# First layer's mixing of a two-layer decoder step: rescaling, convolution taps and order of the streamed chunks

**Trace summary.** How to read it: one execution, slowest core, us unless ns; L and a number is a source line. 1 busy time by engine, 2 the same in 40 slices (tenths; PEclk the granted TensorE clock), 3 DMA queues, 4 the chain that set the end, 5 groups by cost and what they waited for, 6 DMA issues and landing times.

```text
span 1229.9 us, 16521 instructions; the slowest of 8 cores (1206.7 to 1229.9 us)
## 1 busy us (share of the span) xinstructions
PE 1029.8 (84%) x6269; PEld 838.6 (68%) x6269; DVE 624.3 (51%) x1064; ACT 605.5 (49%) x1120; POOL 748.7 (61%) x568
## 2 busy tenths in 40 slices
PE   3977875899977799999999999688888888789865
PEld 2976764789954598999999998585444485322232
DVE  3598698352363452433232123943674576435564
ACT  3622335356445455555555437335558446334554
POOL 3784346049720015878778877456975536867797
PEclk9888787898987799888888988899697778789988
DMA  8752330245510014565554564336793406479973
GB/s 271 238 158 90 105 115 18 71 165 162 170 44 1 1 44 136 178 225 158 169 166 161 173 220 155 103 121 214 237 259 100 178 3 205 122 261 313 296 267 130
DMA packets 55959, 190.66 MB, mean 155 GB/s; under 512 B 8390, under 2 KB 11782, under 8 KB 55240
## 3 DMA queue, kind: packets, MB, share of 16 engines
q1 hardware_dynamic: 52808, 183.00, 46.7%
q0 software_dynamic: 288, 4.72, 1.2%
q10 hardware_dynamic: 2784, 1.89, 0.6%
HBM read 186.51 MB, written 3.07 MB: 154 GB/s over the span
## 4 chain that ended last, share of the span: by engine, by line
PE 51%; DVE 10%; POOL 7%; ACT 6%; DMA 4%; issue 2%; POOLq 0%; ACTq 0%; DVEq 0%
PE bank L601 12%; PE bank L602 12%; PE bank L603 12%; POOL w_lo L589 7%; DMA w_raw<-in_stream 4%; PE bank L1024 2%; PE bank L1009 2%; ACT w_hi L1307 1%; PE bank L1010 1%; PE bank L958 1%; DVE x_sel L2389 1%; ACT km L1307 1%; PE bank L899 1%; PE bank L909 1%; PE bank L1223 1%
## 5 line engine op out<-in xcount | busy, mean ns | idle before, releaser
L589 POOL TENSOR_TENSOR w_lo<-w_raw,w_hi 128x512 fp32r<-128x512 f32 x562 | 746.5, 1359 | 461.4 <-ACT w_hi L1307 461.1
L1307 ACT ACTIVATE w_hi<-w_raw 128x1024 fp32r<-128x1024 f32 x295 | 307.6, 1051 | 226.9 <-DMA w_raw<-in_stream 112.2
L601 PE MATMUL bank<-h_hi,w_hi 128*128 128x258 f32 x1032 | 313.9, 304 | 46.2 <-POOL w_lo L589 20.5
L602 PE MATMUL bank<-h_lo,w_hi 128*128 128x258 f32 x1032 | 309.3, 300 | 0.0
L603 PE MATMUL bank<-h_hi,w_lo 128*128 128x258 f32 x1032 | 308.6, 299 | 0.0
L601 PEld LDWEIGHTS bank<-h_hi,w_hi 128*128 128x128 f32 x1032 | 216.2, 209 | 52.0 <-DVE zt L1924 20.0
L603 PEld LDWEIGHTS bank<-h_hi,w_lo 128*128 128x128 f32 x1032 | 217.4, 211 | 0.0
L602 PEld LDWEIGHTS bank<-h_lo,w_hi 128*128 128x128 f32 x1032 | 217.3, 211 | 0.1
L1940 DVE SCALAR_TENSOR_TENSOR yconv<-u_ext,vecs,yconv 128x256 f32<-128x256 f32 x124 | 97.2, 832 | 0.6
L1924 DVE TENSOR_TENSOR zt<-bank,rstd 128x258 f32<-128x258 f32 x86 | 35.7, 421 | 107.5 <-PE bank L603 103.6
L1009 PE MATMUL bank<-w_hi,h_halves 128*97 128x512 f32 (+1 forms) x113 | 56.2, 498 | 16.6 <-POOL w_lo L589 12.1
(11 more groups left out here) (444 smaller groups left out, 1820.1 us busy)
## 6 DMA issues: line engine op xcount, KB each, us to landing
w_raw<-in_stream SPq DMA_DIRECT2D x331, 512.0 KB, 4.4
tab<-in_tab SPq DMA_DIRECT2D x1, 1734.0 KB, 22.8
xT<-in_x SPq DMA_DIRECT2D x1, 1032.0 KB, 6.8
uk<-in_uk SPq DMA_DIRECT2D x2, 512.0 KB, 7.6
uv<-in_uv SPq DMA_DIRECT2D x2, 512.0 KB, 9.0
out_ret_p<-ret_stage ACTq DMA_DIRECT2D x2, 512.0 KB, 6.9
uk_t<-in_ukt SPq DMA_DIRECT2D x2, 512.0 KB, 7.1
out_ckv_o<-ckvT ACTq DMA_DIRECT2D x2, 258.0 KB, 4.4
```

Source lines behind the costliest of these rows:

```text
L589: ins = pool.tensor_tensor(w_lo[n % RAW][:, half], w_raw[n % RAW][:, half], w_hi[SPLIT_NO[n] % HIGH][:, half].bitcast(F32), ALU.subtract)
L601: a = mm(out, w[0], rhs[0], start=first, stop=False)
L602: mm(out, w[0], rhs[1], start=False, stop=False)
L1307: return A(out, in_, ACT.Copy, **kw)
```

**Timings so far.**

| | us |
|---|---|
| median of 3 runs | 1237.26 |
| lowest and highest | 1234.19 and 1255.85 |
| span of the profiled execution (slowest core, 4) | 1229.9 |
| median span of cores 0 to 3, of cores 4 to 7 | 1211.0, 1226.5 |
| TensorE products busy | 1029.8 (84%) |
| VectorE, ScalarE, POOL busy | 624.3 (51%), 605.5 (49%), 748.7 (61%) |

**Task.**

```python
h = rms_norm(x, g_mix)                       # over D_MODEL = 1024
z = h @ w_in                                 # glu | rq rk rv rg | q_a kv_a k_r | gates a b c
# A: convolution
u = a * sigmoid(gate)                        # glu
y = silu(layer_norm(causal_dwconv(u_ext, w_dw, b_dw)))   # width 31, 512 channels
y_a = y @ w_conv_out
# B: retention, 4 heads, DK 128, DV 256
o = head_group_norm(retention(rope(rq), rope(rk), rv))
y_b = (o * silu(rg)) @ w_ret_out
# C: latent attention, 8 heads of 64 + 32
qm = rms_norm(rope(rms_norm(q_a) @ w_uq)); km = rms_norm([c_kv @ w_uk, k_pe]); y_c = attend(...) @ w_mla_out
x = x + (sig(g_a) * y_a + sig(g_b) * y_b + sig(g_c) * y_c) @ w_out
x = x + SwiGLU(rms_norm(x)); x = x + sigmoid(rms_norm(x) @ w_ple_gate) * (p @ w_ple_proj)
```

**Change tried.** All of it is in the first layer, but for the counter: `chunk_free` becomes four counters, one for each bank. The squares of x are summed first, and h is made already normalised (root, times x and gain in PSUM, split in high and low part), so that no chunk is multiplied by rstd: ScalarE and VectorE read the banks themselves. The taps of two channel tiles are summed in bank 7 of PSUM, and ScalarE copies them out with the bias; tiles 0 and 1 stand among q k and v, tiles 2 and 3 among rg, gate_b and the latents. Retention stands among the chunks of rg, the group norm among gate_b, the convolution's LayerNorm among ret_out, query rotation and head norms among uq and gate_a, and conv_out, now behind ret_out and gate_a, among the attention. `u_ext`, `yconv` and the sampled state lie in the memory of the cache pages, so the gather is issued by POOL ahead of the low parts of gate_a's fifth chunk, behind waits for their last readers. The diff, cut to its core:

```diff
-WIDE = [("glu", 8, 8), ("qk", 8, 8), ("v", 8, 8), ("rg", 8, 8), ("gate_a", 8, 8), ("conv_out", 4, 8),
-        ("gate_b", 8, 8), ("ret_out", 8, 8), ("kvq", 6, 6), ("uq", 3, 8), ("gate_c", 8, 8), ("mla_out", 4, 8),
+WIDE = [("glu", 8, 8), ("qk", 8, 8), ("v", 8, 8), ("rg", 8, 8), ("gate_b", 8, 8), ("kvq", 6, 6), ("ret_out", 8, 8),
+        ("uq_0", 1, 3), ("gate_a_0", 1, 1), ("uq_1", 1, 3), ("gate_a_1", 1, 1), ("uq_2", 1, 2), ("gate_a_2", 6, 6),
+        ("conv_out", 4, 8), ("gate_c", 8, 8), ("mla_out", 4, 8),
         ("w_out", 8, 8), ("ffn_in", 2 * FT, 2 * FT), ("ffn_out", FT, 8), ("ple_gate", 8, 8), ("ple_proj", 2, 8)]
...
-        yconv = at_offset("yconv", CT * T, off_mix, F32, [CT, T])
+        o = names["cache"][0]
+        u_ext = at_offset("u_ext", CT * 288, o, F32, [CT, 288]); o += CT * 288 * 4
+        yconv = at_offset("yconv", CT * T, o, F32, [CT, T]); o += -(-CT * T * 4 // 32) * 32
+        state = at_offset("state", HR * DV, o, F32, [HR, DV]); o += HR * DV * 4
+        v_smp0 = at_offset("v_smp0", 1024, o, F32, [1024]); o += 4096
+        assert o <= names["cache"][0] + NT * KV * 4
...
-            pool.wait_ge(rows_ready.s, 1)
-            gather(0)
             for n in POOL_LOWS:
+                if n == B0[0]["gate_a_2"] + 2:
+
+                    pool.wait_ge(rows_ready.s, 1)
+                    pool.wait_ge(conv_split.s, conv_split.at(0, 1))
+                    pool.wait_ge(conv_stored.s, conv_stored.at(0, 32))
+                    pool.wait_ge(st_stored.s, st_stored.at(0, DMA))
+                    gather(0)
...
-                chunks("glu", range(2), h, lambda k: pe.wait_ge(h_low.s, h_low.at(l, k + 1)))
-                token_sums(l, 0)
-                chunks("glu", range(2, 8), h)
+                def after(stage):
+                    return lambda k: freed(pe, C[stage] + k)
+
+                pe.wait_ge(x_sq.s, x_sq.at(l, KT + 1))
+                mm(bank[4][:, 0:T], ones, et[:, 0, :], start=True, stop=True).then_inc(x_sum.s, 1)
+                chunks("glu", range(8), h, lambda k: pe.wait_ge(h_low.s, h_low.at(l, k + 1)))
...
+                chunks("v", range(6), h)
+                turn_v(0, zt)
+                chunks("v", range(6, 8), h)
+                chunks("rg", (0,), h)
+                turn_v(1, et)
...
+                pe.wait_ge(k_copied.s, k_copied.at(l, 1))
+                ret_scores(0)
+                ret_scores(1)
+                chunks("rg", (3,), h)
+                ret_values(0)
+                chunks("rg", (4,), h)
+                ret_values(1)
+                ret_scores(2)
+                chunks("rg", (5,), h)
+                ret_values(2)
+                ret_scores(3)
+                chunks("rg", (6,), h)
+                ret_values(3)
+                chunks("rg", (7,), h)
...
+
+                pe.wait_ge(conv_done.s, conv_done.at(l, 2))
+                pe.wait_ge(conv_smp.s, conv_smp.at(l, 1))
+                pe.wait_ge(kvq_root.s, kvq_root.at(l, 2))
+                for c in range(CT):
+                    ins = mm(bank[4][:, 0:T], ones, yconv[:, c, :], start=c == 0, stop=c == CT - 1)
+                ins.then_inc(cln_sum.s, 1)
+                chunks("ret_out", (3, 4), s_)
+                pe.wait_ge(cln_sq.s, cln_sq.at(l, 1))
+                for c in range(CT):
+                    ins = mm(bank[5][:, 0:T], ones, et[:, c, :], start=c == 0, stop=c == CT - 1)
+                ins.then_inc(cln_sum.s, 1)
+                chunks("ret_out", (5, 6, 7), s_)
...
+                gate_a_chunk(0)
+                pe.wait_ge(kpe_ready.s, kpe_ready.at(l, 1))
+                pe.wait_ge(cln_centred.s, cln_centred.at(l, 1))
+                pe.wait_ge(cln_root.s, cln_root.at(l, 1))
+                query_rot(0)
+                query_rot(1)
+                for hd in range(3, 6):
+                    uq_chunk(hd)
+                query_rot(2)
+                gate_a_chunk(1)
+                query_rot(3)
+                head_sum(0)
+                head_sum(1)
+                for hd in range(6, 8):
+                    uq_chunk(hd)
...
+                    if hd + 3 < KT:
+                        conv_out_chunk(hd + 3)
...
+                for k in range(KT):
+                    A((et if k < 4 else zt)[:, k % 4, :], xT[:, k, :], ACT.Square).then_inc(x_sq.s, 1)
+                cut_to(B["glu"] + 1)
+                act.wait_ge(x_sum.s, x_sum.at(l, 1))
+                rsqrt_mean(bank[4][:, 0:T], bank[4][:, 0:T], D).then_inc(x_root.s, 1)
+                for k in range(KT):
+                    act.wait_ge(first_h.s, k + 1)
+                    copy(h_hi[:, k, :], bank[5 + k % 3][:, 0:T]).then_inc(h_high.s, 1)
+                    if k % 2 and k < 7:
+                        cut_to(B["glu"] + (k + 1) // 2 + 1)
+                for j in range(4):
+                    cut_to(B["glu"] + 2 * j + 2 + AHEAD)
+                    freeing_sigmoid(et[:, j, :], C["glu"] + 2 * j + 1)
...
+                def freeing_sigmoid(out, c):
+
+                    z = bank[c % 4][:, 0:T]
+                    act.wait_ge(chunk_ready.s, c + 1)
+                    A(out, z, ACT.Exp, scale=-1.0).then_inc(bank_free[c % 4].s, 1)
+                    freed(act, c)
+                    A(out, out, ACT.Ln, bias=1.0).then_inc(act_step.s, asteps.one())
+                    act.wait_ge(act_step.s, asteps.n)
+                    A(out, out, ACT.Exp, scale=-1.0).then_inc(exp_ready.s, 1)
...
+                def conv_copy(i):
+                    act.wait_ge(taps_done.s, taps_done.at(l, i + 1))
+                    for e in range(2):
+                        ins = A(yconv[:, 2 * i + e, 0:TP], bank[7][:, e * TP:e * TP + TP], ACT.Identity, bias=col(l, "b_dw", 2 * i + e))
+                    ins.then_inc(conv_done.s, 1)
...
+                def first_scale(k):
+                    if k >= 3:
+                        v.wait_ge(h_low.s, h_low.at(l, k - 2))
+                    stt(bank[5 + k % 3][:, 0:T], xT[:, k, :], col(l, "g_mix", k), bank[4][:, 0:T], ALU.mult, ALU.mult).then_inc(first_h.s, 1)
+
+                def first_low(k):
+                    v.wait_ge(h_high.s, h_high.at(l, k + 1))
+                    v.wait_ge(first_h.s, k + 1)
+                    tt(h_lo[:, k, :], bank[5 + k % 3][:, 0:T], h_hi[:, k, :].bitcast(F32), ALU.subtract).then_inc(h_low.s, 1)
+
+                v.wait_ge(x_root.s, x_root.at(l, 1))
+                first_scale(0)
+                for k in range(1, KT):
+                    first_scale(k)
+                    first_low(k - 1)
+                first_low(KT - 1)
+
...
-                def taps(*runs):
-
-                    for j in range(max(n for _, _, n in runs)):
-                        for ct, first, n in runs:
-                            if j < n:
-                                w = first + j
-                                if ct in tap_done:
-                                    v.wait_ge(dve_step.s, tap_done[ct])
-                                stt(yconv[:, ct, 0:TP], u_ext[:, ct, w:w + TP], col(l, "w_dw", ct * 32 + w), yconv[:, ct, 0:TP], ALU.mult, ALU.add)\
-                                    .then_inc(dve_step.s, steps.one())
-                                tap_done[ct] = steps.n
...
+                def taps(first_ct, w, n):
+
+                    for w in range(w, min(w + n, TAPS)):
+                        for ct in (first_ct, first_ct + 1):
+                            out = bank[7][:, ct % 2 * TP:ct % 2 * TP + TP]
+                            u, weight = u_ext[:, ct, w:w + TP], col(l, "w_dw", ct * 32 + w)
+                            if w == 0:
+                                ins = v.tensor_scalar(out, u, weight, None, ALU.mult)
+                            else:
+                                v.wait_ge(dve_step.s, tap_done[ct])
+                                ins = stt(out, u, weight, out, ALU.mult, ALU.add)
+                            if w == TAPS - 1 and ct % 2:
+                                ins.then_inc(taps_done.s, 1)
+                            else:
+                                ins.then_inc(dve_step.s, steps.one())
+                            tap_done[ct] = steps.n
 
...
-                    take("qk", m)
-                    taken("qk", m)
-                    tt(et[:, r, :], zt[:, r, :], tb("rope_c", T, i * T), ALU.mult).then_inc(dve_step.s, steps.one())
-                    tt(qk[lo, m, :], zt[hi, r, :], tb("rope_s", T, i * T, hi), ALU.mult).then_inc(dve_step.s, steps.one())
-                    tt(qk[hi, m, :], zt[lo, r, :], tb("rope_s", T, i * T, lo), ALU.mult).then_inc(dve_step.s, steps.one())
+                    i, c = m // 4, C["qk"] + m
+                    z = bank[c % 4]
+                    v.wait_ge(chunk_ready.s, c + 1)
+                    tt(qk[lo, m, :], z[hi, 0:T], tb("rope_s", T, i * T, hi), ALU.mult).then_inc(dve_step.s, steps.one())
+                    tt(qk[hi, m, :], z[lo, 0:T], tb("rope_s", T, i * T, lo), ALU.mult).then_inc(dve_step.s, steps.one())
                     settled()
```

(204 more changed lines are left out.)

670 lines of the change are left out of this document (323 added, 347 removed).

**After the run.** Run time went down by 7.6%.

The kernel after takes 1142.92 us in the median of five runs, the kernel before 1234.54 us in five; the ratio is 0.9245, with a 95% interval of 0.9225 to 0.9266. That is 92 us, nearly twice the 48 us of the prediction, and outside its range. In some executions the cores of one die are granted a lower clock and the time is some per cent longer: the medians hold such runs, the ratios leave them out.

A forecast was written before the change was run, and what follows sets the result against it. TensorE was taken to bound the first layer's mixing, by filled stretches and 83 us of holes. Holes minus 58, start plus 4, denser work plus some 6: net minus 48 from 1237, 1189 us, 8 in 10 between 1166 and 1215.

The forecast's parts named there:

- denser work gives back some 6 us: First layer's mixing: filled stretches have a granted clock of 0.84 against 0.83 and 0.87 now, giving back some 6 us.
- The holes: 58 us fewer were forecast: TensorE between 20 and 500 us: of 83 us of holes some 25 stay, minus 58.
- The start was to cost 4 us more: Program start: the first chunk must wait for the squares, their sum and the root, adding some 4 us.
- a part of the old kernel's 16.4 us ahead of its first product: Program start: the gather no longer ahead of the first w_lo (16.4 of the 20.5 us) partly pays the added 4 us.
- Taps in PSUM at about half of 832 ns: Convolution taps on VectorE: written to PSUM, they take an estimated half of 832 ns, judged from the rstd product reading PSUM.
- The second layer keeps its time: Second layer, behind the changed first layer's mixing: its time was to stay the same.
- The fear of a clock near 0.80 in filled stretches: First layer's mixing: clock towards 0.80 costs 20 us, held banks and waits leave 50 us of holes; then about 1228 us.

**Why the prediction was wrong.**

The direction and the place were right: the gain lies in the first layer's mixing, and it comes from TensorE's holes there. The range missed, since the forecast was 48 us and the change brought 92 (1234.54 to 1142.92 us, ratio 0.9245).

- **The main cause** is that the holes of TensorE went, and that with them it spent less time on a low clock. Up to the last sum of the mixing, at 499.2 us before and 400.3 after, its idle time fell by 67.1 us (99.6 to 32.5), and its busy time for nearly the same products by 31.8 us (399.6 to 367.8), as the granted clock rose from 0.84 to 0.92 before 240 us and from 0.87 to 0.94 behind. Nearly all of the latter is time at the lower level, 1.2 GHz: TensorE was busy 78.5 us at a clock of 0.50 before and 17.0 after. Ahead of 240 us it was 39.7 against none. Behind 240 us it was 38.8 against 17.0, and there small products in a row go with the 0.50 too, so how much of that part is owed to holes is open.
- **The step that failed: "denser work gives back some 6 us".** The prediction took the mean clocks of 0.83 and 0.87 as those of the old kernel's filled stretches, and 0.84 as the price of density, so that 6 us of the gain would be lost. But those means held the time at 0.50, and the holes had their own price. In the stretch of the kernel before with the 13.6 us wait for the last taps, the clock is 0.50, and the first products behind it still run at 1.2 GHz. Three holes of some 7 us put into the new kernel made its mixing end 28 us later on one core for 20.7 us of idle time; each cost 2.2 to 2.6 us of slow products beside its length. As a part of the gain the term was -6, and measured +32. Of the 51 us by which the mixing gained more than forecast (99 against 48) this is 38.

Core 4 of the kernel before, at that wait:

```profile
204.00:208.00 4.00, 0.00 (x0) 0.00 (x0) 3.96 (x6) 0.82 (x2) 2.50 (x2) 0.50 0.00 0
208.00:212.00 4.00, 0.00 (x0) 0.00 (x0) 3.90 (x6) 2.53 (x6) 2.50 (x2) 0.50 0.01 2
212.00:216.00 4.00, 3.76 (x10) 3.06 (x11) 0.27 (x2) 0.00 (x0) 0.16 (x1) 0.55 0.00 0
216.00:220.00 4.00, 2.64 (x15) 2.20 (x14) 2.27 (x6) 1.06 (x1) 0.00 (x0) 1.00 0.00 0
```

- **The holes: 58 us fewer were forecast, 67 went.** Of the 32.5 us that stay, 15.2 lie ahead of 16.4 us, where the old kernel's first product begins, and 17.3 behind, where the forecast left 25 and 83 stood before: 66 us fewer there.
- **The start was to cost 4 us more**, an estimate without a row behind it. Instead TensorE was busy 13.5 of the first 30 us, against 8.6. The forecast put a part of the old kernel's 16.4 us ahead of its first product down to the gather of the cache pages. That is wrong: the old kernel with only this gather moved away from the start waited 16.4 us there again and took the same time (ratio 1.0003), and VectorE held TensorE up soon after as before.
- **Taps in PSUM at about half of 832 ns: this held.** They took 482. But not because a PSUM operand is faster: a tap in SBUF took 478 in the median too. Of the 124 in SBUF 45 took over 600 ns, up to 1602; POOL was subtracting when 43 of these began and when none of the other 79 did, and they ended some 280 ns behind a subtraction's end. In PSUM 82 of 120 began while POOL was subtracting, and none took over 490. The Trainium skill, page "SBUF — State Buffer", section "SBUF: two separate sides", says that a VectorE operation with two SBUF inputs and a GpSimd one that reads SBUF exclude each other for a whole instruction. These counts agree, and another SBUF operation of VectorE too (the group norm's product in the new kernel: 483 to 1545 ns). In the old order, taps in PSUM alone brought 2.3% (1209 to 1180 us, ratio 0.977, 0.9705 to 0.9836), under a third of the whole; the mixing alone ended some 37 us earlier by it, where the whole change brings some 98 (cores without a clock of 0.81, on several chips). The new order without them made the mixing end 22 us later than with them (414.3 against 392.2 us on core 4, on two chips), of which 18 are holes: ScalarE, waiting for the last tap, could neither round weights nor copy v.
- **Chains among chunks, and h normalised ahead,** are the larger part by what is left, but the parts of this were not run one by one. The one that was, conv_out among the attention's heads, is worth some 5 us (1114.79 us with it ahead of them against 1110.23), and this through the clock, 0.68 against 0.92 between 280 and 320 us, for the holes stayed the same (35.9 and 36.1 us). How the remainder divides between h normalised ahead and the order of the other chains is open.
- **"The second layer keeps its time" missed by 10.5 us.** From the last sum to the end the span took 730.7 us before and 741.2 after, with the same products. The 240 us that follow were granted 0.84 and 0.82; on core 0 they were granted 0.94 and 0.83. So part of the gain was given back behind the changed code, on that chip; why is not shown. On another the rest did not grow (712.4 us in the old kernel with its gather moved, 709.0 in the new one, core 4), and the new one was granted 1.00 in those 240 us and took 1110 us.

The fear of a clock near 0.80 in filled stretches was not empty: between 30 and 90 us the new kernel was granted 0.83. The Trainium skill, page "TensorE: Matmul & The Clock Gate", Part 1, states 13/16 of the clock, which is 0.81, once three cores of a die run dense products. The filled stretches of 0.81 in this pair agree (500 to 620 us in the new kernel). On the other chip none of the eight cores was granted 0.81 in the mixing of the same kernel, and 30 to 90 us had 1.00 on core 4; there the measurement decides. What was wrong was to price that 0.80 against a mean of 0.85, which already held the 0.50 of the old kernel's holes.

**What to carry to other kernels.**

A hole of TensorE of some 7 us cost about a third more than its length here, for the products behind it run at half speed for a while, and some holes of 2 to 3.5 us cost clock too; so add up the holes that a change closes, and then look at the clock of the stretches with holes, not only of the filled ones. A mean duration far above the median (832 against 478 ns) says that an operation is being held, here by POOL at the SBUF side; moving an operand that is read and written again to PSUM takes it out of that. When chains are set among chunks, each engine's fixed order makes the slowest member of a chain hold all behind it, so speed up that member first.

**What the runs showed of the hardware that was not expected.**

- The same kernel, with the same products, was granted 0.83 on one chip and 1.00 on another between 30 and 90 us, and took 1142.92 and 1110.23 us; the kernel before took 1234.54 and 1213.78. The ratio to the kernel before was 0.9157 there, against 0.9245; whether a denser kernel always gains more where more is granted, two chips don't show.
- Behind each of three inserted holes of 6.4 to 8.3 us TensorE ran at a clock of 0.50 for some 3 to 6 us, in a kernel changed in nothing else.
- The clock was 0.50 for 20 us in which TensorE was busy 18.8, when it ran only the 66 small products of attention's heads; with full chunks among them it was 0.94 in the same 20 us.
- A gather of 2.36 MB taken from the front of the program, where DMA is 0.88 busy over 30 us, changed the time by nothing (ratio 1.0003).
